# Key and query products of the memory attention: two matmuls per weight block in place of three, sums made by ScalarE and VectorE

## The chip, the cores and the metric

The kernel runs on one core of a Trainium2 chip. The metric is the time of one execution on the device in microseconds (us); three runs of the kernel before were timed. A profile is one more execution, recorded by the hardware profiler. The engines are named as in the profile: PE is TensorE (PEld its weight loads), ACT is ScalarE, DVE is VectorE, POOL is GpSimd and SP is SyncE, which issues most of the transfers.

## What is computed

Two transformer blocks run one after the other on 256 tokens of width 1024, all in float32. The first block mixes three branches (gated linear attention, pooling, a masked attention), then a feed-forward network of inner width 2816. The second block has a feed-forward network, a mixer of two attentions, an attention on a memory of 256 rows, and a second feed-forward network. The change touches the attention on the memory:

```python
def memory_cross_attention(h, mem_n, w_q, w_kv, w_o):
    b, s, _ = h.shape
    q = (h @ w_q).reshape(b, s, MEM_HEADS, MEM_HEAD_DIM) * (MEM_HEAD_DIM ** -0.5)
    k, v = jnp.split(mem_n @ w_kv, 2, axis=-1)
    k = k.reshape(b, -1, MEM_HEADS, MEM_HEAD_DIM)
    v = v.reshape(b, -1, MEM_HEADS, MEM_HEAD_DIM)
    p = jax.nn.softmax(jnp.einsum('bshd,bmhd->bhsm', q, k).astype(jnp.float32), axis=-1)
    o = jnp.einsum('bhsm,bmhd->bshd', p.astype(v.dtype), v).reshape(b, s, D_MODEL)
    return o @ w_o
```

It has 4 heads of width 256. `h` and `mem_n` are the tokens and the memory after an RMS normalisation with a gain; `mem_n @ w_kv` doesn't depend on the tokens.

## The kernel before

**Products in parts.** Every weight is split into an upper part, rounded to the format that TensorE multiplies in one pass (fp32r), and a lower part, the rest; so are the features. A product is the sum of three: upper weights by upper features, lower weights by upper features, upper weights by lower features. The normalisation's factor per token is left out of the features and multiplied onto the product afterwards.

**Units.** All weights lie in one stream, cut into 355 units of 128 x 1024 values (512 KB each, `unit_plan`, line 103). SP fetches a unit into one of four buffers `raw` (`fetch`, called by `split` in `sync`), ScalarE writes its upper part (`whi` or `whi_b`, line 1348), VectorE its lower part (`wlo` or `wlo_b`, line 1698), and TensorE multiplies it (`unit`, from line 849). There are four slots for the parts, so ScalarE waits until the unit four before is multiplied, and SP fetches unit u + 4 when the lower part of unit u is done. The split runs two units ahead of the multiplication (`AHEAD`).

**The order.** `order` (line 311) writes one list of steps by hand: split, unit, end of a product, a step of a side task. Each engine runs down the same list and takes its own part of each step, in order, waiting on semaphores for the others. So an operation that waits holds up everything behind it on its engine.

**Kinds of products.** `PRODUCTS` (line 278) gives each product a kind. Kind "a" has the features as the stationary operand and 512 weight columns moving. Kind "b" (lines 894 to 903) has a 128x128 weight block stationary and 256 tokens moving: three matmuls of 256 columns per block, all into the same 256 columns of a bank, so two blocks of columns share a bank. Kind "d" (lines 904 to 911), used by the feed-forward networks, also has the weights stationary, but the upper block meets upper and lower features at once, 512 moving columns that fill a bank, and the lower block meets the upper features and is added to the bank's first half. Per block there are two matmuls, and the bank's two halves have to be added afterwards. In the feed-forward networks ScalarE copies the second halves of two banks to SBUF (`out_gu`, line 1422) and VectorE adds them to the first halves (line 1861), scales by the tokens' factor (line 1869) and goes on.

**The products that change.** The memory's keys are `mkv0` and `mkv1`, 512 columns each, four units each, kind "b", into two banks each. VectorE scales them at their end by `kept` (line 1768) into `ckT`, one product of 512 columns per bank. `mkv0` stands between the first block's mixer and its feed-forward network, `mkv1` between that network and the memory's values `mkv2` and `mkv3` (kind "a"). In both the transposes and splits of the next normalised features (`new1_0`, `new1_1`, `new2_0`, `new2_1`) lie ahead of the third and the fourth unit, on TensorE (line 955), ScalarE (lines 1363 and 1364) and VectorE (line 1711). Behind them comes the root of the next normalisation (`rest1`, `rest2`): VectorE sums the squares (line 1735), POOL takes the root, VectorE refines it (lines 1723 to 1729) and makes a diagonal (line 1743).

The queries are `cq0` to `cq3`, one product per head, 256 columns, two units, kind "b", one bank each, scaled by `kept` into `cqT` (line 1771, two instructions per head). `cq0` and `cq1` are woven, unit by unit. After each product a side task of four steps is started (`mem0` to `mem3`): scores on TensorE (line 1279), their maxima on VectorE (lines 2242, 2245), exponentials on ScalarE (line 1594); a step without work except VectorE's normalisation (lines 2248, 2250); transposes on TensorE (line 1288) and a copy on ScalarE; the values on TensorE (line 1298) and the split of the result (lines 1360, 1708). The side task takes one step after each unit. In a woven pair the step of `mem0` stands between the last unit of `cq1` and the end of `cq1`:

```python
            yield "unit", name, j, u
            yield from tick()
            if u == chunks[halves[1]][-1]:
                yield from split_to(u + ahead)
            if j == 2 * n - 1:
                yield "end", name, 0, 0
                if name in then:
                    spawn(then[name])
```

For `cq2` and `cq3` the end stands ahead of the step (`end_first=True`). The scores wait for `ps.out("cq...")`, which `kept` signals. The eight banks of PSUM are two rings of four, one for products ("big") and one for side tasks ("small").

## Time and profile before

| | |
|---|---|
| median of three runs | 1069.23 us (1067.39 to 1070.19) |
| profiled execution, device time | 1069.51 us |
| its span, first to last instruction | 1067.6 us |
| PE busy | 1049.3 us, 98% |
| DVE busy | 765.1 us, 72% |
| ACT busy | 592.8 us, 56% |
| POOL busy | 30.4 us, 3% |
| granted TensorE clock, mean | 0.996 |
| weight units fetched | 355 of 512 KB, 4.1 us from issue to landing |

Busy time of PE is modelled from the starts of matmuls, and matmuls overlap; the distance between starts tells more than their durations. A bracket in a row gives the idle time of the engine just before the instruction, and what ended it.

### The profile page before, as it was taken

What the parts mean: (1) busy time and instruction counts of PE and PEld (TensorE: products, weight loads), DVE (VectorE), ACT (ScalarE), POOL (GpSimd) and SP (SyncE); (2) the same over time, 40 slices, a digit from 0 to 9 for tenths busy, and PEclk for the clock granted to TensorE, in tenths of its full rate; (3) what the DMA queues carried; (4) which work ended last, traced back from release to release, by engine and by line L of the source; (5) the groups of instructions that cost most, each with busy time, mean ns of one, the idle gap of its engine ahead of it and who ended that gap; (6) DMA issues with size and microseconds to landing.
All of it is one profiled execution on the core that took longest, in us unless ns stands there. A gap on an engine that the chain in (4) does not pass through costs nothing.

```text
span 1067.6 us, 16464 instructions
## 1 busy us (share of the span) xinstructions
PE 1049.3 (98%) x6486; PEld 939.9 (88%) x6486; DVE 765.1 (72%) x1299; ACT 592.8 (56%) x974; POOL 30.4 (3%) x49
## 2 busy tenths in 40 slices
PE   9999999999999999999999999999999999999997
PEld 8898878899999989899898899888788988999986
DVE  5787665978888855678787555867777557888854
ACT  6643575556555644555565446546645446555642
POOL 0000500000000000000000002000000000000000
PEclk9999999999999999999999999999999999999999
DMA  8655546666666765677787669433465344666662
GB/s 282 232 176 168 195 154 204 226 199 188 204 203 198 243 191 175 217 267 210 257 267 223 185 211 326 152 114 124 138 244 191 119 157 161 200 205 204 215 198 81
DMA packets 63816, 210.91 MB, mean 198 GB/s; under 512 B 7451, under 2 KB 14803, under 8 KB 62844
## 3 DMA queue, kind: packets, MB, share of 16 engines
q1 hardware_dynamic: 63452, 209.57, 60.4%
q8 instruction: 51, 0.84, 0.3%
q10 hardware_dynamic: 288, 0.29, 0.1%
q14 instruction: 25, 0.20, 0.1%
HBM read 206.41 MB, written 5.27 MB: 198 GB/s over the span
## 4 chain that ended last, share of the span: by engine, by line
PE 81%; DVE 8%; ACT 4%; DMA 4%; issue 1%; SPq 1%; POOL 0%; POOLq 0%; DVEq 0%; ACTq 0%
PE ps L908 20%; PE ps L891 12%; PE ps L893 11%; PE ps L892 11%; PE ps L910 10%; PE ps L899 3%; PE ps L902 3%; PE ps L901 3%; DMA raw<-in_wflat 3%; DVE wlo L1698 2%; DVE wlo_b L1698 1%; PE ps L955 1%; ACT whi L1348 1%; PE ps L1088 1%; DMA x<-in_x 1%
## 5 line engine op out<-in xcount | busy, mean ns | idle before, releaser
L908 PE MATMUL ps<-hT,whi_b 128*128 128x512 f32 x1056 | 348.4, 384 | 2.8 <-DVE hT L1711 2.6
L910 PE MATMUL ps<-hT,wlo_b 128*128 128x256 f32 x1056 | 288.6, 273 | 0.0
L1698 DVE TENSOR_TENSOR wlo<-raw,whi 128x1024 fp32r<-128x1024 f32 x176 | 215.3, 1236 | 94.7 <-ACT whi L1348 94.1
L1698 DVE TENSOR_TENSOR wlo_b<-raw,whi_b 128x1024 fp32r<-128x1024 f32 (+1 forms) x186 | 220.0, 1190 | 33.4 <-ACT whi_b L1348 32.8
L1348 ACT ACTIVATE whi<-raw 128x1024 fp32r<-128x1024 f32 x176 | 181.9, 1054 | 101.8 <-PE ps L893 74.7
L908 PEld LDWEIGHTS ps<-hT,whi_b 128*128 128x128 f32 x1056 | 200.3, 190 | 32.3 <-DVE hT L1711 2.8
L1348 ACT ACTIVATE whi_b<-raw 128x1024 fp32r<-128x1024 f32 (+1 forms) x186 | 188.4, 1024 | 28.7 <-PE ps L893 13.7
L910 PEld LDWEIGHTS ps<-hT,wlo_b 128*128 128x128 f32 x1056 | 203.5, 193 | 0.0
L1422 ACT ACTIVATE f_small_part<-ps 128x512 f32<-128x512 f32 x66 | 39.5, 599 | 139.7 <-PE ps L910 139.7
L891 PE MATMUL ps<-whi,hT 128*128 128x512 f32 (+1 forms) x256 | 99.0, 387 | 1.2 <-DVE wlo L1698 1.0
L891 PE MATMUL ps<-whi,f_hid_hi 128*128 128x512 f32 x256 | 97.1, 379 | 0.0
L892 PE MATMUL ps<-wlo,f_hid_hi 128*128 128x512 f32 x256 | 97.0, 379 | 0.0
L893 PE MATMUL ps<-whi,f_hid_lo 128*128 128x512 f32 x256 | 97.0, 379 | 0.0
L892 PE MATMUL ps<-wlo,hT 128*128 128x512 f32 (+1 forms) x256 | 95.4, 372 | 0.0
L893 PE MATMUL ps<-whi,hT 128*128 128x512 f32 (+1 forms) x256 | 95.4, 372 | 0.0
L899 PE MATMUL ps<-hT,whi_b 128*128 128x256 f32 x288 | 81.4, 283 | 0.3 <-DVE wlo_b L1698 0.3
L902 PE MATMUL ps<-hT,whi_b 128*128 128x256 f32 x288 | 79.2, 275 | 0.0
L901 PE MATMUL ps<-hT,wlo_b 128*128 128x256 f32 x288 | 79.2, 275 | 0.0
L1861 DVE TENSOR_TENSOR f_sg<-ps,f_small_part 128x256 f32<-128x256 f32 x66 | 32.0, 484 | 56.3 <-ACT f_small_part L1422 56.3
L891 PEld LDWEIGHTS ps<-whi,hT 128*128 128x128 f32 x256 | 48.4, 189 | 12.3 <-issue 4.0
L899 PEld LDWEIGHTS ps<-hT,whi_b 128*128 128x128 f32 x288 | 55.2, 192 | 2.5 <-issue 1.4
L901 PEld LDWEIGHTS ps<-hT,wlo_b 128*128 128x128 f32 x288 | 55.2, 192 | 0.2
(350 smaller groups left out, 1621.9 us busy)
## 6 DMA issues: line engine op xcount, KB each, us to landing
raw<-in_wflat SPq DMA_DIRECT2D x355, 512.0 KB, 4.1
wide<-scratch SPq DMA_DIRECT2D x1, 2048.0 KB, 10.7
m_w<-in_cmp_k_w SPq DMA_DIRECT2D x4, 512.0 KB, 6.3
m_w<-in_cmp_v_w SPq DMA_DIRECT2D x4, 512.0 KB, 5.5
m_alibi<-in_c_alibi SPq DMA_DIRECT2D x1, 1536.0 KB, 7.3
m_xT<-in_xT SPq DMA_DIRECT2D x4, 256.0 KB, 5.6
x<-in_x SPq DMA_DIRECT2D x2, 512.0 KB, 8.7
m_memT<-in_memT SPq DMA_DIRECT2D x1, 1024.0 KB, 6.5
```

What stands on the lines that cost most here:

```text
L891: e.matmul(o, xh, in_turn(hi[:, k, :]), start=first and k == 0, stop=False)
L892: e.matmul(o, xh, in_turn(lo[:, k, :]), start=False, stop=False)
L893: r = e.matmul(o, xl, in_turn(hi[:, k, :]), start=False, stop=last and k == kt - 1)
L899: e.matmul(o, hi[:, k, c], in_turn(xs.h(k0 + k)), start=first and k == 0 and f % 2 == 0, stop=False, skip_group_check=True)
L901: e.matmul(o, lo[:, k, c], in_turn(xs.h(k0 + k)), start=False, stop=False, skip_group_check=True)
L902: r = e.matmul(o, hi[:, k, c], in_turn(xs.l(k0 + k)), start=False, stop=last and k == kt - 1, skip_group_check=True)
L908: e.matmul(o[:, :], hi[:, k, c], xs.hl(k0 + k), start=first and k == 0, stop=False, skip_group_check=True)
L910: r = e.matmul(o[:, 0:256], lo[:, k, c], in_turn(xs.h(k0 + k)), start=False, stop=last and k == kt - 1, skip_group_check=True)
L1348: e.activation(slot(whi, u)[:, w], raw[u % NRAW][:, w], ACT.Copy).then_inc(*w_hi.did(u, c))
L1422: e.activation(small_part[:, :, :], psum[:, b:b + 2, 256:512], ACT.Copy).then_inc(*hid_s.did(i, c))
L1698: e.tensor_tensor(slot(wlo, u)[:, w], raw[u % NRAW][:, w], slot(whi, u)[:, w].bitcast(F32), ALU.subtract).then_inc(*w_lo.did(u, c))
L1861: e.tensor_tensor(o, ps.tile(name, j)[:, 0:256].rearrange("p (b a) -> p a b", a=2), small_part[:, j, :].rearrange("p (b a) -> p a b", a=2) ...
```

## The change

- `mkv0` and `mkv1` are cut into halves of 256 columns (`mkv0a`, `mkv0b`, `mkv1a`, `mkv1b`) of two units each, and these and `cq0` to `cq3` become kind "d": two matmuls per block. Each half and each head takes two banks. The number and size of the units stay.
- The memory's features `n4_hi` and `n4_lo` become one tile `n4`, at the same addresses, so that one moving operand can run over both.
- At the end of each of these products ScalarE copies the second halves of both banks to `ckT` or `cqT` (`second_parts`, new).
- VectorE then adds the banks' first halves onto that, in place, bank by bank, and scales the sum by the tokens' factor, in place (`summed`, new, for `kept`): one product of 512 columns for the keys, two of 256 with the factor 1/16 for a head. A new semaphore tells that the scaling is done; the scores and the store of the keys wait for it.
- The transposes of the next features move with the third and fourth unit of `mkv0` and `mkv1`, which are now the units of the second half; the end of the first half lies ahead of them.

```diff
@@ memory(n)
-        add(f"mkv{n}", "mem_w_kv_2", _cols((512 * n, 512 * n + 512)), D)
+        for part, a, b in ((("a", 0, 256), ("b", 256, 512)) if n < 2 else (("", 0, 512),)):
+            add(f"mkv{n}{part}", "mem_w_kv_2", _cols((512 * n + a, 512 * n + b)), D)
@@ PRODUCTS
-            "vsw": ("a", "n3"), "mkv0": ("b", "n4"), "mkv1": ("b", "n4"), "mkv2": ("a", "n4"), "mkv3": ("a", "n4"),
-            **{f"cq{h}": ("b", "n5") for h in range(4)}}
+            "vsw": ("a", "n3"), **{f"mkv{n}{part}": ("d", "n4") for n in range(2) for part in "ab"}, "mkv2": ("a", "n4"), "mkv3": ("a", "n4"),
+            **{f"cq{h}": ("d", "n5") for h in range(4)}}
@@ order
-    yield from product("mkv0", {2: lambda: do("new1_0"), 3: lambda: do("new1_1")})
+    yield from product("mkv0a")
+    yield from product("mkv0b", {0: lambda: do("new1_0"), 1: lambda: do("new1_1")})
...
-    yield from product("mkv1", {2: lambda: do("new2_0"), 3: lambda: do("new2_1")})
+    yield from product("mkv1a")
+    yield from product("mkv1b", {0: lambda: do("new2_0"), 1: lambda: do("new2_1")})
@@ build
-        n4_hi, n4_lo = (m1.new(n, [128, 8, T], F32R, off=n4_off + 8192 * i) for i, n in enumerate(("n4_hi", "n4_lo")))
+        n4 = m1.new("n4", [128, 2, 8, T], F32R, off=n4_off)
+        n4_hi, n4_lo = n4[:, 0], n4[:, 1]
...
+        part_s, kept_v = signal("second_parts"), signal("sums_scaled")
...
-        parts["n4"] = Split(n4_hi, n4_lo, 0, on_lower("n4"))
+        parts["n4"] = Split(n4_hi, n4_lo, 0, on_lower("n4"), both=n4)
@@ mem_head, TensorE
-                q.wait_ge(*ps.out(f"cq{h}", 0))
+                q.wait_ge(*kept_v.at(f"cq{h}"))
@@ scalar
+            def second_parts(name, out):
+                b = ps.first(name, 0)
+                q.wait_ge(*used.at(ends[name]))
+                e.activation(out.rearrange("p i (a j) -> p i a j", a=2),
+                             psum[:, b:b + 2, 256:512].rearrange("p i (j a) -> p i a j", a=2), ACT.Copy).then_inc(*part_s.did(name))
...
+                for i in range(2):
+                    ended[f"mkv{n}{'ab'[i]}"] = lambda n=n, i=i: second_parts(f"mkv{n}{'ab'[i]}", ckT[:, 4 * n + 2 * i:4 * n + 2 * i + 2, :])
...
+            for h in range(4):
+                ended[f"cq{h}"] = lambda h=h: second_parts(f"cq{h}", cqT[:, 2 * h:2 * h + 2, :])
@@ vector
+            def summed(name, out, scale=1.0):
+
+                m = norm_of(name)
+                q.wait_ge(*used.at(ends[name]))
+                q.wait_ge(*part_s.at(name))
+                for i in range(2):
+                    o = out[:, i, :].rearrange("p (a j) -> p a j", a=2)
+                    e.tensor_tensor(o, ps.tile(name, i)[:, 0:256].rearrange("p (j a) -> p a j", a=2), o, ALU.add).then_inc(*ps.emptied(name, i))
+                q.wait_ge(*ps.out("across", m.i))
+                if scale == 1.0:
+                    for i in range(2):
+                        q.wait_ge(*ps.out(name, i))
+                    e.tensor_tensor(out, out, m.rT[:, :].unsqueeze(1).to_broadcast([128, 2, T]), ALU.mult).then_inc(*kept_v.did(name))
+                else:
+                    for i in range(2):
+                        q.wait_ge(*ps.out(name, i))
+                        r = e.scalar_tensor_tensor(out=out[:, i, :], in0=out[:, i, :], scalar=scale, in1=m.rT[:, :], op0=ALU.mult,
+                                                   op1=ALU.mult)
+                    r.then_inc(*kept_v.did(name))
...
-                ended[f"mkv{n}"] = lambda n=n: kept(f"mkv{n}", ckT[:, 4 * n:4 * n + 4, :])
+                for i in range(2):
+                    ended[f"mkv{n}{'ab'[i]}"] = lambda n=n, i=i: summed(f"mkv{n}{'ab'[i]}", ckT[:, 4 * n + 2 * i:4 * n + 2 * i + 2, :])
...
-                ended[f"cq{h}"] = lambda h=h: kept(f"cq{h}", cqT[:, 2 * h:2 * h + 2, :], 1.0 / 16, 1)
+                ended[f"cq{h}"] = lambda h=h: summed(f"cq{h}", cqT[:, 2 * h:2 * h + 2, :], 1.0 / 16)
@@ sync, put_by
-                        q.wait_ge(*ps.out(f"mkv{n}", i))
+                        q.wait_ge(*kept_v.at(f"mkv{n}{'ab'[i]}"))
```

## Rows read from the trace of the kernel before

**Rows 1.** The page's first part: busy time, share of the span, instructions.

```profile
PE 1049.3 (98%) x6486; PEld 939.9 (88%) x6486; DVE 765.1 (72%) x1299; ACT 592.8 (56%) x974; POOL 30.4 (3%) x49
```

**Rows 2.** Groups by line and shape: busy us, mean ns, idle before, releaser.

```profile
L908 PE MATMUL ps<-hT,whi_b 128*128 128x512 f32 x1056 | 348.4, 384 | 2.8 <-DVE hT L1711 2.6 <-DVE wlo_b L1698 0.3
...
L910 PE MATMUL ps<-hT,wlo_b 128*128 128x256 f32 x1056 | 288.6, 273 | 0.0
...
L1813 DVE TENSOR_TENSOR m_mixed<-m_mixed,m_mtmp 128x512 f32<-128x512 f32 x8 | 5.5, 692 | 0.3
...
L902 PE MATMUL ps<-m_n_lo,whi_b 128*128 128x256 f32 x64 | 17.6, 275 | 0.0
```

**Rows 3.** Timeline of TensorE, 243 to 254 us: start, us, instruction.

```profile
243.09 0.28 PE L899 MATMUL ps<-m_n_hi,whi_b 128*128 128x256 f32 x1
...
245.43 0.38 PE L908 MATMUL ps<-hT,whi_b 128*128 128x512 f32 x1
...
253.95 0.38 PE L908 MATMUL ps<-hT,whi_b 128*128 128x512 f32 x1
```

**Rows 4.** Timeline of ScalarE, then VectorE, 267 to 269 us, first feed-forward.

```profile
267.12 0.60 ACT L1422 ACTIVATE f_small_part<-ps 128x512 f32<-128x512 f32 x1 [2.14 <-PE ps L910]
...
267.62 1.05 ACT L1348 ACTIVATE whi_b<-raw 128x1024 fp32r<-128x1024 f32 x1
...
267.85 0.49 DVE L1861 TENSOR_TENSOR f_sg<-ps,f_small_part 128x256 f32<-128x256 f32 x1 [0.94 <-ACT f_small_part L1422]
...
268.25 0.44 DVE L1861 TENSOR_TENSOR f_hh<-ps,f_small_part 128x256 f32<-128x256 f32 x1
...
268.69 1.23 DVE L1698 TENSOR_TENSOR wlo_b<-raw,whi_b 128x1024 fp32r<-128x1024 f32 x1
```

**Rows 5.** Timeline of VectorE and TensorE around the end of mkv0.

```profile
246.43 1.28 DVE L1768 TENSOR_TENSOR m_ckT<-ps,rT 128x512 f32<-128x512 f32 x2
...
248.25 1.23 DVE L1698 TENSOR_TENSOR wlo_b<-raw,whi_b 128x1024 fp32r<-128x1024 f32 x1 [0.54 <-ACT whi_b L1348]
...
251.82 1.22 DVE L1698 TENSOR_TENSOR wlo_b<-raw,whi_b 128x1024 fp32r<-128x1024 f32 x1
...
253.29 0.38 PE L908 MATMUL ps<-hT,whi_b 128*128 128x512 f32 x1
```

**Rows 6.** Timeline of VectorE and TensorE after mkv1.

```profile
433.67 1.23 DVE L1698 TENSOR_TENSOR wlo<-raw,whi 128x1024 fp32r<-128x1024 f32 x1 [0.53 <-ACT whi L1348]
...
437.25 1.22 DVE L1698 TENSOR_TENSOR wlo<-raw,whi 128x1024 fp32r<-128x1024 f32 x1
...
438.63 0.38 PE L891 MATMUL ps<-whi,m_n_hi 128*128 128x512 f32 x1
```

**Rows 7.** Timeline of VectorE, ScalarE and TensorE at the scores of heads 0 and 1.

```profile
836.37 0.75 DVE L1771 SCALAR_TENSOR_TENSOR cm_cqT<-ps,rT 128x256 f32<-128x256 f32 x2
...
836.50 0.47 ACT L1594 ACTIVATE cm_cP<-ps,sm 128x256 f32<-128x256 f32 x1 [5.59 <-DVE sm L2245]
...
837.41 1.05 ACT L1348 ACTIVATE whi_b<-raw 128x1024 fp32r<-128x1024 f32 x1
...
838.05 1.89 PE L1279 MATMUL ps<-m_ckT,cm_cqT 128*128 128x256 f32 x8
```

**Rows 8.** Timeline of VectorE and TensorE at the end of cq3.

```profile
854.70 0.69 DVE L1708 TENSOR_TENSOR cm_oT_lo<-ps,cm_oT_hi 128x512 fp32r<-128x512 f32 x1 [0.22 <-ACT cm_oT_hi L1360]
...
855.50 0.69 DVE L2250 TENSOR_TENSOR cm_cP<-cm_cP,sm 128x512 f32<-128x512 f32 x1
...
856.46 0.60 PE L1288 MATMUL ps<-cst,cm_cP 128*128 128x128 f32 x4
```

**Rows 9.** Timeline of TensorE at the start of the last feed-forward network.

```profile
887.84 0.45 PE L908 MATMUL ps<-hT,whi_b 128*128 128x512 f32 x1 [2.56 <-DVE hT L1711]
```

**Rows 10.** Stretches: length, busy us of PE, PEld, DVE, ACT, POOL, then PEclk, DMA.

```profile
210.00:211.00 1.00, 0.23 (x2) 0.20 (x2) 1.00 (x2) 0.19 (x1) 0.00 (x0) 1.00 0.06 25
...
880.00:892.00 12.00, 9.44 (x47) 8.05 (x46) 9.01 (x20) 7.57 (x17) 0.89 (x2) 0.86 0.55 200
```

## The prediction

> **What bounds the kernel now.** I read the page's busy shares first. TensorE is busy for 98% of the span [rows 1], so only a matmul that starts sooner, or a wait put in front of one, can move the end. Then the groups by line and shape, for what one instruction takes [rows 2]; but matmuls overlap, so their means don't add up to time. What counts is the distance between starts, in the timeline [rows 3]: a unit of the old form starts its second block of three products at 243.09 and its last seven blocks end at 245.43, where the first product of the next stage starts, so a block of three 256-column products takes 2.34 / 7 = 0.334 us. From there to 253.95 lie 26 blocks of the new form (one 512-column, one 256-column): 8.52 / 26 = 0.328 us. Last I read VectorE and ScalarE around the three places of the change, since both run in program order and feed TensorE: which of their steps lands just ahead of the matmul that needs it.
>
> **Part 1, the products.** 64 blocks of mkv0 and mkv1 and 64 of the four cq change form. 128 x (0.334 - 0.328) = 0.8 us, taken as 0.9 with the rounding of the starts; 0.056 us for a unit of 8 blocks. The durations would say something else: 3 x 275 ns against 384 + 273 ns [rows 2], 168 ns a block; that is overlap counted twice and comes back as a rival. The Trainium skill (TensorE: Matmul & The Clock Gate, section "Wait — 56ns, not 53.3ns?") gives start to start as columns over 2.4 GHz plus about 2.5 ns; by that the new form saves only that fixed part, 2.5 ns a block, 0.3 us in all. By that rule the sum below would be some 0.4 us higher; the trace's old block is slower than the rule and the row decides.
>
> **Part 2, the second halves.** Eight ScalarE copies of 128x512 are added. The nearest row is the same copy of the feed-forward stage: 0.60 us, with 0.50 from its start at 267.12 to the next operation, and 0.13 from its end to VectorE's add [rows 4]. The new one reads its bank with a stride of two, which the trace doesn't show for ScalarE; bounds 0.5 (the row's distance) and 1.2 (the stride halves the rate). I take 0.60, because VectorE's adds of the same row read the bank with that stride at no visible price.
>
> **Part 3, the adds and the scaling.** Per product VectorE makes two 256-column adds: starts 267.85 and 268.25, next operation at 268.69, so 0.84 us [rows 4]. Then the scaling on SBUF. For mkv it is one 512-column product, nearest row 0.69 us [rows 2]; operations behind one another overlap by up to 0.09 (0.49 us long, 0.40 apart [rows 4]) and the wait on the add gives a little back, so I take 0.65. A half of mkv then costs 1.49 us on VectorE where the old scaling took 1.28 for a whole one [rows 5]. For cq the two scaled products stay (0.75 us for two [rows 7]) and the adds come on top. In all VectorE gets 16 x 0.42 = 6.7 us more and ScalarE 8 x 0.60 = 4.8; both have idle time [rows 1], so what counts is where.
>
> **Place 1, mkv0.** VectorE updates x, splits weights and features, makes the old scaling at 246.43 and then has its one wait of this stretch, 0.54 us, so that the split of the next unit starts at 248.25 [rows 5]. The new order puts the first half's 1.49 us in ahead of the first feature split and 1.49 us in place of the old scaling: the split starts at 246.43 + 1.49 + 1.49 = 249.41, 1.16 us later. Behind that split in VectorE's queue stand the sum of squares, the wait for POOL's root, the diagonal, and then the split of the feed-forward's fourth unit at 251.82; all move by 1.16, to 252.98, and that split (1.22 us long, with 0.06 to reach TensorE) is ready at 254.26. TensorE wants it at 253.29 [rows 5]. Lateness 0.97, call it **1.0 us**. The 0.2 us that mkv0's products save don't help: the late chain starts from x's update, which the change doesn't move. The earlier steps (feature splits, first three units) come out level or up to 0.1 us late by the same shift, and are swallowed in this wait. ScalarE's copies stand before the splits of units that aren't due yet, and the queue of weight loads on SP moves with the splits, four units ahead; cover is some 2 us, and without it each late load would cost its own delay.
>
> **Place 2, mkv1.** The same order of work with nearly the same wait (0.53 us before 433.67), so the same 1.16: the split behind the root moves from 437.25 to 438.41 and is ready 1.28 later, at 439.69 [rows 6]. TensorE wants its unit at 438.63. **1.1 us.** Here the memory values' products follow, whose units are shorter, so the slack was smaller from the start.
>
> **Place 3, the heads.** The step order decides. TensorE multiplies cq1's last unit, then scores head 0; on ScalarE the step of head 0 (its exponentials) comes before the end of cq1. So cq1's copy can't start before the exponentials are done. These wait for the peaks until 836.50 and let the next operation in at 837.41 [rows 7]; the saving of one unit makes that 837.35. Then 0.60 copy, 0.13 to VectorE, 0.84 adds, 0.77 scaling, 0.06 to TensorE: cq1 is ready at 839.75. Behind VectorE's wait for that copy stands the split of cq3's first unit, due only two units later. Before, VectorE scaled it at 836.37, while ScalarE was still at the exponentials, and TensorE took head 1's scores at 838.05 without waiting [rows 7]. Late by 1.7 us against before (TensorE itself stands 1.8 us, as it arrives 0.12 earlier). Three more units save 0.17. For head 3's product VectorE makes its adds ahead of head 2's normalisation, which ended at 855.50 + 0.69 = 856.19, 0.27 us before TensorE's transposes at 856.46 [rows 8]: 0.84 us more, less the 0.22 that VectorE waited there at 854.70, less 0.21 of the slack (0.06 is the way to TensorE), 0.4 us late. Heads 0 and 2 come out covered: their copies find ScalarE free, and a whole unit of 2.6 us lies before their scores. Place 3: 1.7 - 0.17 + 0.4 = **1.9 us**. That each head takes two banks instead of one costs nothing while the adds empty a pair some 3 us before its next use; without that cover TensorE would wait for the adds, 0.84 us.
>
> **Sum.** 1.0 + 1.1 + 1.9 = +4.0 us; the products' gain is inside these, except where a wait swallows it. The profiled execution took 1069.51 us (span 1067.6, 1.9 around it), 0.28 above the median of the three runs. 1073.5 against that execution, **1073.2 us** against the median, 0.37% slower. Bounds: 2.8 if a second step is 0.2 us shorter than the rows say (it counts twice in places 1 and 2, once or twice in place 3), and 5.2 if the copy takes 1.2 (0.6 more in place 3, and 0.3 in each of the others, where VectorE would be there only 0.3 us after the copy as the row has it).
>
> **Rivals.**
> *The clock falls.* TensorE's longest wait of the trace in a dense stretch is 2.56 us [rows 9], and the granted clock of that stretch is 0.86: for a while the lower of the two levels, 1.2 in place of 2.4 GHz, which is 0.14 x 12 = 1.7 us lost [rows 10]. A stop with only 0.23 us of matmuls in one microsecond left it at 1.00 [rows 10]. The new stop of 1.8 us at head 1 lies between. The Trainium skill (the same page, "HAM oscillation — how this bites in real kernels") says that idle gaps return the clock to its lower level; the trace agrees for 2.56 us. If it falls: +5.7, 1074.9 us.
> *The feeding places are covered.* VectorE's part in places 1 and 2 has 1.2 us of lateness against slacks of 0.2 to 0.3 us; if the in-place adds and products on SBUF overlap better than the PSUM rows, so that a product's second step costs 0.9 us and not 1.49, both splits arrive in time. For it: operands out of the bank are the dearer ones. Against: the SBUF-only rows are no shorter [rows 2]. Then only place 3 is left, less the gain of mkv: 1.9 - 0.4 = +1.5, 1070.7 us.
> *Not slower: all waits are hidden.* If besides that ScalarE reaches cq1's copy before head 0's exponentials, head 1's scores wait for nothing. The point from which it decides is 836.5: a copy issued ahead of it is free, one behind it costs the whole chain. Then only the gain is left: -0.9, 1068.3 us. Against it: the written order has the step of head 0 ahead of cq1's end.
> *Durations are what counts.* 128 x 168 ns = 21.5 us faster, 1047.7 us. Against it: starts of 0.334 us for what the durations call 0.825.
>
> **How the numbers follow.** Forecast 0.50, clock 0.18, feeding covered 0.20, all hidden 0.09, durations 0.03. About 0.3% (3.2 us) is what a measurement of this kernel can tell from no change, and the three runs of before spread nearly as far. Of the forecast some four fifths lie above 3.2 us (its bounds begin at 2.8): slower 0.40 + 0.18 = 0.58; faster is the durations' case, 0.03; the same is the rest, 0.39. The range leaves out the all-hidden and the durations' case and a few per cent at each end: from 1069.9 (0.8 under the covered case, for the spread of the runs) to 1076.0 (1.1 above the clock's case, for a slower copy).
>
> **What would show it.** Right: TensorE waits of about 1 us for a weight split in the second chunk of the first feed-forward and at mkv2's last unit; a wait of 1.7 to 1.9 us ahead of head 1's scores, whose releaser is VectorE's scaling of cq1; ScalarE's copy for cq1 directly behind head 0's exponentials; block distance 0.328 us in all changed products. Wrong: block distance in the changed products above 0.334 us (operands of the memory's features slower), a copy far over 0.6 us, stalls at other heads, or a span that falls by more than 1 us.

## The result

The changed kernel takes 1073.03 us (median of 8 executions, 1070.73 to 1073.68) against 1069.35 us of the kernel before (8 executions): a ratio of 1.0028, 95% interval 1.0017 to 1.0039. The forecast was 1073.2 us, within 1069.9 to 1076.0. In a second comparison the ratio was 1.0036, 1.0023 to 1.0049. So the change costs some 3 to 4 us. The total came out near the forecast; of its terms one was missing and several were a little off, and the sum hid that.

The page of the changed kernel, first part, columns as in [rows 1]:

```profile
PE 1050.7 (98%) x6358; PEld 937.0 (87%) x6358; DVE 771.4 (72%) x1315; ACT 596.7 (56%) x982; POOL 30.6 (3%) x49
```

There are 128 matmuls fewer, as 128 blocks went from three products to two, yet TensorE is not less busy; VectorE got 6.3 us more and ScalarE 3.9 us. TensorE's waits in the changed kernel (line, releaser: us in total, times, longest) show where the end moved:

```profile
PE ps L896 <- DVE wlo L1713: 2.6, 6, 0.8
...
PE ps L1284 <- DVE cm_cqT L1806: 1.4, 1, 1.4
PE ps L913 <- DVE wlo_b L1713: 1.2, 3, 0.6
```

The second is new: head 1's scores wait for the scaled sums of cq1. The other two groups stood at 1.6 us in 4 waits and at 0.3 in one before; what came to them most is the weight splits of mkv2 (0.71) and of the first feed-forward network (0.57). Place 1, the first feed-forward, in the timelines of VectorE, then TensorE (start, us, instruction), answers to [rows 5]:

```profile
248.19 0.75 DVE L1797 TENSOR_TENSOR m_ckT<-ps,m_ckT 128x256 f32<-128x256 f32 x2
249.04 0.69 DVE L1802 TENSOR_TENSOR m_ckT<-m_ckT,rT 128x512 f32<-128x512 f32 x1
249.65 1.22 DVE L1713 TENSOR_TENSOR wlo_b<-raw,whi_b 128x1024 fp32r<-128x1024 f32 x1
...
253.21 1.22 DVE L1713 TENSOR_TENSOR wlo_b<-raw,whi_b 128x1024 fp32r<-128x1024 f32 x1
...
253.65 0.27 PE L915 MATMUL ps<-hT,wlo_b 128*128 128x256 f32 x1
254.49 0.48 PE L913 MATMUL ps<-hT,whi_b 128*128 128x512 f32 x1 [0.57 <-DVE wlo_b L1713]
```

The adds and the scaling fill the place of VectorE's old idle 0.54 us, the split behind them starts at 249.65 instead of 248.25, the one behind the root at 253.21 instead of 251.82, and TensorE stands for it. The bracket counts from the modelled end of a matmul; from start to start TensorE loses 0.73 us here (0.84 in place of 0.11) and 0.10 more at the product that had waited. A further 0.3 us stands at the network's first product. Place 2, behind mkv1, in the same two timelines, answers to [rows 6]:

```profile
436.09 1.22 DVE L1713 TENSOR_TENSOR wlo<-raw,whi 128x1024 fp32r<-128x1024 f32 x1
...
439.65 3.49 DVE L1713 TENSOR_TENSOR wlo<-raw,whi 128x1024 fp32r<-128x1024 f32 x3
...
440.92 0.48 PE L896 MATMUL ps<-whi,m_n 128*128 128x512 f32 x1 [0.71 <-DVE wlo L1713]
```

Place 3, the heads, in the timelines of ScalarE, VectorE and TensorE, answers to [rows 7]:

```profile
839.07 0.46 ACT L1605 ACTIVATE cm_cP<-ps,sm 128x256 f32<-128x256 f32 x1
...
839.52 0.59 ACT L1398 ACTIVATE cm_cqT<-ps 128x512 f32<-128x512 f32 x1
...
840.21 0.76 DVE L1797 TENSOR_TENSOR cm_cqT<-ps,cm_cqT 128x256 f32<-128x256 f32 x2 [1.64 <-ACT cm_cqT L1398]
840.88 0.75 DVE L1806 SCALAR_TENSOR_TENSOR cm_cqT<-cm_cqT,rT 128x256 f32<-128x256 f32 x2
...
841.69 1.56 PE L1284 MATMUL ps<-m_ckT,cm_cqT 128*128 128x256 f32 x6 [1.44 <-DVE cm_cqT L1806]
```

cq1's copy starts directly behind head 0's exponentials, VectorE has stood 1.64 us for it, and TensorE 1.44 us for VectorE. What these waits cost is read from the distance between two instructions of TensorE that both kernels have. The table gives, for stretches between such marks (their times in the first trace of the kernel before), by how much the stretch is longer than there, in us. "Again" is a second trace of the same kernel; the other columns are the experiments of the next section.

| stretch | what ends it | before again | changed | changed again | e1 | e2 | e3 | e8 | e4 | e5 | e6 |
|---|---|---|---|---|---|---|---|---|---|---|---|
| 0 to 241.88 | transposes within mkv0 | 0.11 | 0.21 | 0.23 | 0.19 | 0.33 | -0.32 | 1.70 | 1.72 | 0.56 | 0.48 |
| to 255.91 | root, first feed-forward | 0.00 | 1.10 | 1.09 | 1.09 | 0.38 | 0.38 | -0.06 | 0.00 | 1.09 | -0.06 |
| to 427.30 | transposes within mkv1 | 0.00 | -0.06 | -0.06 | -0.06 | -0.06 | -0.06 | -0.06 | 0.00 | -0.06 | -0.06 |
| to 441.22 | root, behind mkv2 | 0.00 | 1.15 | 1.15 | 1.16 | 0.47 | 0.47 | -0.06 | 0.00 | 1.16 | -0.02 |
| to 638.85 | root, second mixer | 0.39 | 0.66 | 0.10 | 0.31 | -0.02 | 0.28 | 0.17 | 0.40 | 0.11 | 0.09 |
| to 794.76 | transposes of y | 0.06 | -0.83 | -0.83 | -0.83 | -0.82 | -0.82 | -0.81 | -0.70 | -0.82 | -0.52 |
| to 833.64 | head 0's scores | -0.02 | -0.13 | -0.13 | -0.14 | -0.14 | -0.13 | -0.13 | -0.14 | 0.00 | -0.13 |
| to 838.05 | head 1's scores | 0.00 | 1.54 | 1.54 | -0.06 | 1.54 | -0.06 | -0.06 | 1.53 | 0.00 | -0.06 |
| to 847.74 | head 2's scores | 0.00 | -0.02 | -0.02 | -0.05 | -0.02 | -0.04 | -0.05 | -0.02 | 0.00 | -0.12 |
| to 856.90 | head 3's scores | 0.00 | 0.20 | 0.20 | 0.20 | 0.19 | 0.20 | 0.19 | 0.20 | 0.00 | -0.06 |
| 884.24 to 897.44 | start of the last feed-forward | -1.67 | -0.01 | -0.01 | -1.67 | -1.67 | -1.67 | 0.00 | -0.05 | -0.01 | -1.68 |
| 0 to the end | | -1.14 | 3.80 | 3.23 | 0.14 | 0.16 | -1.77 | 0.83 | 2.95 | 2.04 | -2.14 |

Stretches not listed differ by 0.02 or less. Three lines (the first, the one to 638.85 and the one at the last feed-forward) differ between two traces of the same kernel; the others repeat to 0.06 us, those of the changed kernel to 0.01. Without these three lines the change's own price is 1.10 - 0.06 + 1.15 - 0.83 - 0.13 + 1.54 - 0.02 + 0.20 = 2.95 us, a ratio of 1.0028, which is what the first comparison measured.

### The profile page after: what moved, and what is told of

Its sections match the earlier page's. It is cut to its first block, busy times and chain, and to the rows that moved or that the text cites. A ratio compares the mean times of both kernels' runs of the same rounds, so it can differ in the third digit from the quotient of the medians.

```text
span 1071.4 us, 16232 instructions
## 1 busy us (share of the span) xinstructions
PE 1050.7 (98%) x6358; PEld 937.0 (87%) x6358; DVE 771.4 (72%) x1315; ACT 596.7 (56%) x982; POOL 30.6 (3%) x49
## 4 chain that ended last, share of the span: by engine, by line
PE 77%; DVE 12%; ACT 4%; DMA 4%; issue 2%; SPq 1%; POOL 0%; POOLq 0%; DVEq 0%; ACTq 0%
PE ps L913 20%; PE ps L896 11%; PE ps L898 11%; PE ps L897 11%; PE ps L915 10%; DMA raw<-in_wflat 3%; DVE wlo L1713 2%; PE ps L904 2%; PE ps L906 2%; PE ps L907 2%; DVE wlo_b L1713 2%; ACT whi L1353 1%; PE ps L1093 1%; DMA x<-in_x 1%; PE ps L1008 1%
## 5 line engine op out<-in xcount | busy, mean ns | idle before, releaser
L913 PE MATMUL ps<-hT,whi_b 128*128 128x512 f32 x1120 | 371.1, 385 | 3.9 <-DVE hT L1726 2.5
L913 PEld LDWEIGHTS ps<-hT,whi_b 128*128 128x128 f32 x1120 | 212.8, 190 | 35.8 <-DVE hT L1726 2.8
L915 PEld LDWEIGHTS ps<-hT,wlo_b 128*128 128x128 f32 x1120 | 216.4, 193 | 0.1
L904 PE MATMUL ps<-hT,whi_b 128*128 128x256 f32 x224 | 62.9, 281 | 0.3 <-DVE wlo_b L1713 0.3
L907 PE MATMUL ps<-hT,whi_b 128*128 128x256 f32 x224 | 61.7, 276 | 0.0
L896 PEld LDWEIGHTS ps<-whi,f_hid_hi 128*128 128x128 f32 x256 | 48.5, 190 | 6.7
L898 PEld LDWEIGHTS ps<-whi,f_hid_lo 128*128 128x128 f32 x256 | 48.5, 190 | 6.7
```

The lines of the kernel that those rows point to most:

```text
L896: e.matmul(o, xh, in_turn(hi[:, k, :]), start=first and k == 0, stop=False)
L898: r = e.matmul(o, xl, in_turn(hi[:, k, :]), start=False, stop=last and k == kt - 1)
L904: e.matmul(o, hi[:, k, c], in_turn(xs.h(k0 + k)), start=first and k == 0 and f % 2 == 0, stop=False, skip_group_check=True)
L907: r = e.matmul(o, hi[:, k, c], in_turn(xs.l(k0 + k)), start=False, stop=last and k == kt - 1, skip_group_check=True)
L913: e.matmul(o[:, :], hi[:, k, c], xs.hl(k0 + k), start=first and k == 0, stop=False, skip_group_check=True)
L915: r = e.matmul(o[:, 0:256], lo[:, k, c], in_turn(xs.h(k0 + k)), start=False, stop=last and k == kt - 1, skip_group_check=True)
```

## Experiments: where the price is made

The theory of the forecast: VectorE's adds and scaling ahead of the weight splits make places 1 and 2, and the order of ScalarE's program (cq1's copy behind head 0's exponentials) makes place 3. The rivals: ScalarE's copies delay the splits; the chain of copy, adds and scaling is too long wherever it stands; one common loss stretches the whole run.

**e1, the order alone.** In the interleaved loop over cq0 and cq1:

```diff
             yield "unit", name, j, u
+            if name == "cq1" and j == 2 * n - 1:
+                yield "end", name, 0, 0
             yield from tick()
...
             if j == 2 * n - 1:
-                yield "end", name, 0, 0
+                if name != "cq1":
+                    yield "end", name, 0, 0
```

> The changed kernel with one move: the end of the product cq1 (ScalarE's copy, VectorE's adds and scaling) stands ahead of head 0's softmax steps in both engines' programs, instead of behind them; the work is the same, instruction for instruction. Theory (program order: the copy of 0.59 us waited behind head 0's exponentials, not for its product): the copy starts within 0.3 us of the end of cq1's product, the scaled sums are there before TensorE is done with head 0's scores and the next unit, the 1.44 us wait of head 1's scores is gone, and the time falls by 1.4 us against the change (head 0's peaks may come up to 0.7 us later, which nobody waits for). That is +2.3 us against the kernel before, a ratio of 1.0021. Rival (the work itself is too long: copy, two adds and scaling are some 2.1 us behind the product, wherever they stand): a wait of 0.7 to 1.4 us stays ahead of head 1's scores, or moves to head 0's, and the time falls by less than 0.7 us.

Measured: 1.0012 (1.0003 to 1.0022); its own price by the table is 1.31 us, 1.0012. In the timelines of ScalarE, VectorE and TensorE of this run the copy starts ahead of head 0's exponentials, and head 1's scores follow the last product without a wait:

```profile
835.56 0.60 ACT L1401 ACTIVATE cm_cqT<-ps 128x512 f32<-128x512 f32 x1 [1.82 <-PE ps L918]
...
836.26 0.75 DVE L1800 TENSOR_TENSOR cm_cqT<-ps,cm_cqT 128x256 f32<-128x256 f32 x2 [0.19 <-ACT cm_cqT L1401]
836.93 0.75 DVE L1809 SCALAR_TENSOR_TENSOR cm_cqT<-cm_cqT,rT 128x256 f32<-128x256 f32 x2
...
839.71 1.46 PE L1287 MATMUL ps<-m_ckT,cm_cqT 128*128 128x256 f32 x6
```

The stretch to head 1 goes from +1.54 to -0.06. The same work costs nothing there once its place in the program is earlier; the rival of the long chain falls. Head 0's peaks are taken 0.3 us later behind its scores than in the changed kernel, and nobody waits for that. The 0.20 on the way from head 2 to head 3 stays: that is cq3's adds ahead of head 2's normalisation, not cq1's order (in e6, without adds, the stretch is at -0.06).

**e2, the scaling later.** The adds stay at the ends; the scaling goes to steps of its own:

```diff
-    yield from ffn(0)
+    yield from ffn(0, later={4: {0: lambda: do("scale0a")}, 6: {0: lambda: do("scale0b")}})
...
-                self.rT = rTs[i % 2]
+                self.rT = rT4 if i == 4 else rTs[i % 2]
```

> The changed kernel with the scaling of the four memory key halves (512 columns, 0.61 us each on VectorE) taken from the end of each half to chunks 4 and 6 of the first FFN and chunks 3 and 4 of the second, where VectorE has idle time; norm 4's root across the partitions gets its own buffer for it, and the write to DRAM of the keys moves from chunk 1 to chunk 5 of the second FFN. ScalarE's copies and the adds stay where they are. Theory (VectorE's work ahead of the weight splits is what TensorE waits for, 0.57 us in the first FFN and 0.71 us in mkv2): both waits shrink by 0.6 us or more, and the time falls by 1.2 to 1.9 us against the change, to +1.8 to +2.5 us against the kernel before (1.0017 to 1.0023). Rival (ScalarE's four copies, in front of the upper halves of the next units, are what makes the splits late): both waits stay within 0.2 us of 0.57 and 0.71, and the time moves by less than 0.4 us. Second rival (what leaves the ends comes back in the FFN chunks): new waits at chunks 4 and 6 and at 3 and 4, and the same time.

Measured: 1.0009 (0.9999 to 1.0020). The two places fall from 1.10 and 1.15 to 0.38 and 0.47, so 1.4 us are gained, and the moved scalings cause no new wait: the stretches to 427.30 and 638.85 are no longer than in the changed kernel. TensorE's waits there shrink by 0.39 (0.57 to 0.18) and 0.45, a little less than the 0.6 asked for. So VectorE's work is the larger cause, but the first rival has a part of the truth: what is left is ScalarE's copy. The second has none. In the timelines of ScalarE and VectorE:

```profile
247.49 0.57 ACT L1400 ACTIVATE m_ckT<-ps 128x512 f32<-128x512 f32 x1
247.97 2.01 ACT L1355 ACTIVATE whi_b<-raw 128x1024 fp32r<-128x1024 f32 x2
...
248.17 0.76 DVE L1799 TENSOR_TENSOR m_ckT<-ps,m_ckT 128x256 f32<-128x256 f32 x2 [0.60 <-ACT m_ckT L1400]
249.04 1.22 DVE L1715 TENSOR_TENSOR wlo_b<-raw,whi_b 128x1024 fp32r<-128x1024 f32 x1
```

The split at 249.04 starts when ScalarE's first upper half is there (247.97 and 1.05 us, the length of one of the two), and that stands behind the copy. Before, the upper half began directly behind the squares, and the split started at 248.25 [rows 5]. ScalarE's timeline there:

```profile
247.16 2.00 ACT L1348 ACTIVATE whi_b<-raw 128x1024 fp32r<-128x1024 f32 x2
```

Two engines were late by nearly the same amount, so repairing one leaves the other.

**e3, both moves.**

> The two moves of the runs before it together: the end of cq1 ahead of head 0's softmax steps, and the scaling of the memory key halves in FFN chunks where VectorE is idle. Theory (the two repairs touch separate places, so they add): no wait ahead of head 1's scores, and the starts of the first FFN and of mkv2 lose 0.4 and 0.5 us against the kernel before, as with the later scaling alone; from the two traces 0.4 + 0.5 + 0.2 (head 2's normalisation behind cq3's adds) less the gain of the query products 0.1 to 0.3: +0.8 to +1.0 us against the kernel before, a ratio of 1.0008. Rival (they feed on one another: with cq1 early the next late thing shows up, at head 0's peaks or at co): +1.5 us or more, with a new wait between 838 and 884 us.

Measured: 1.0000 (0.9989 to 1.0011); own price by the table -0.06 us. The places add as the theory says (0.38, 0.47, and -0.06 at head 1), and no new wait appears between 838 and 884 us. The expected +0.8 to +1.0 us left out the 0.8 us to 794.76, which is no repair of these moves (below).

**e8, the squares behind.** On top of e3, the last two squares of the next norm go behind the second half's copy and the next upper half:

```diff
-    yield from ffn(0, later={4:
+    yield from ffn(0, {0: lambda: do("squares1")}, {4:
...
-        yield from product(f"mkv{n}")
+        yield from product(f"mkv{n}", {0: lambda: do("squares2")} if n == 2 else {})
```

> The two moves together (cq1's end early, the key halves scaled in FFN chunks) and a third: on ScalarE the last two squares of the norm that follows each of mkv0 and mkv1 go behind the copy of the second half and behind the next weight split, instead of ahead of both. It rests on what the run with the later scaling left at the two places: there the copy of the second half starts at 247.49, behind the squares, VectorE idles 0.60 us for it, and the next split and the root follow 0.8 us later than in the kernel before. Theory (that copy's 0.57 us in ScalarE's queue is what is left of the two places): the remaining 0.4 and 0.5 us go, the sums of squares are taken at the kernel before's time within 0.3 us, and the time is 0 to -0.7 us against the kernel before, a ratio of 0.9994 to 1.0000. Rival (the later squares make the root later by as much as the earlier split wins): +0.5 to +1.2 us, with a wait behind the root of 0.3 us or more at either place.

Measured: 0.9995 (0.9986 to 1.0005). Places 1 and 2 are gone (-0.06 and -0.06). ScalarE's and VectorE's timelines:

```profile
247.27 0.60 ACT L1403 ACTIVATE m_ckT<-ps 128x512 f32<-128x512 f32 x1
247.76 1.05 ACT L1358 ACTIVATE whi_b<-raw 128x1024 fp32r<-128x1024 f32 x1
...
248.85 0.74 DVE L1805 TENSOR_TENSOR m_ckT<-ps,m_ckT 128x256 f32<-128x256 f32 x2
249.52 1.21 DVE L1721 TENSOR_TENSOR wlo_b<-raw,whi_b 128x1024 fp32r<-128x1024 f32 x1
250.65 0.15 DVE L1758 TENSOR_TENSOR stat<-stat 128x2 f32<-128x2 f32 x1
```

This run is 1.70 us behind the first trace of before at that point (the first line of the table), so the split starts 0.4 us earlier than there, relative to TensorE, and the sum of squares at 250.65 too: 249.39 + 1.70 would be 251.09. In the kernel before, VectorE's timeline has it at

```profile
249.39 0.15 DVE L1735 TENSOR_TENSOR stat<-stat 128x2 f32<-128x2 f32 x1
```

This version is faster than the changed kernel by some 3.5 to 4.4 us (0.9995 against 1.0028 and 1.0036; 4.0 by the table). Against the kernel before it is 0.5 us ahead, with 1.0000 inside the interval: not told apart.

**e4 and e5, one half of the change each.** e4 takes the new form, the copies and the adds for cq0 to cq3 alone (the first pair of lines), e5 for mkv0 and mkv1 alone (the second):

```diff
-**{f"mkv{n}{part}": ("d", "n4") for n in range(2) for part in "ab"},
+"mkv0": ("b", "n4"), "mkv1": ("b", "n4"),
...
-**{f"cq{h}": ("d", "n5") for h in range(4)}}
+**{f"cq{h}": ("b", "n5") for h in range(4)}}
```

> The change in the query products (cq0 to cq3) alone; the memory key products mkv0 and mkv1 are as in the kernel before. Theory (three separate places, whose prices add): only the place at the heads is left, +1.55 us against the kernel before, a ratio of 1.0014, with the wait ahead of head 1's scores at 1.4 us, and stages ahead of 800 us as in the kernel before within 0.3 us. Rival (a loss that is common to the whole run, such as a clock that is a little lower, or where TensorE's waits fall against the loads): the time stays near the change's +3.7 us, or falls out of the sum with the run of the key products alone by over 1 us.

> The change in the memory key products (mkv0 and mkv1) alone; the query products are as in the kernel before. Theory (three separate places, whose prices add): the places in the first FFN and in mkv2 are left, 0.93 and 0.99 us, with up to 0.3 us more from the weights' other cutting into units; +1.9 to +2.2 us against the kernel before, a ratio of 1.0018 to 1.0021, and from the query products to the heads the kernel before's waits. Rival (common to the whole run): near +3.7 us, or out of the sum with the run of the query products alone by over 1 us.

Measured: e4 1.0016 (1.0005 to 1.0028), e5 1.0011 (1.0002 to 1.0020). That their sum, 0.0027, is near the 0.0028 of the whole says little, as the intervals are that wide and both halves have the gain ahead of 794.76. What decides is the table: each has exactly the places of its own half, to 0.01 us, and 0.00 at those of the other. The rival of a common loss falls. Two things were missed: e5 came under the expected 1.0018 to 1.0021, and e4's stretch to 794.76 is 0.70 shorter, although all the work that it changes comes behind 794 us. The ratios of e1 and e2 came under the expected ones too, by 0.0009 and by 0.0008 or more: these started from the medians' 3.7 us and didn't have the 0.8 us at 794.76 (below).

**e6, the products alone.** VectorE scales the first bank half straight out of PSUM; no copies, no adds:

```diff
             def second_parts(name, out):
...
+                pass
...
-                    e.tensor_tensor(o, ps.tile(name, i)[:, 0:256].rearrange("p (j a) -> p a j", a=2), o, ALU.add)
+                    e.tensor_tensor(o, p2, w, ALU.mult)
```

> The new products on TensorE alone: no copies on ScalarE and no adds on VectorE; VectorE scales the first bank halves straight out of PSUM into the keys and queries, so the product of the upper weights with the features' lower part is left out of them. Theory (TensorE's gain is 128 blocks of 0.006 to 0.007 us, and every loss comes from the copies and adds): -0.9 us against the kernel before in the four products, up to +0.3 us back where two short scalings more stand ahead of the splits; no wait over 0.3 us at the first FFN, mkv2 or head 1 that the kernel before doesn't have; a ratio of 0.9991 to 0.9997. Rival (the form itself costs: other units of the weights, four banks held at once, other loads): +0.5 us or more with waits in the products or at f0gu0 and f0gu1.

Measured: 0.9994 (0.9985 to 1.0003). No place costs anything: -0.06 and -0.02 at the feeding places, -0.13 - 0.06 - 0.12 - 0.06 = -0.37 over the four cq. The four cq give the forecast's 0.4 us. mkv0 and mkv1 give 0.14 between the marks where 0.4 was forecast. A part lies ahead of the first mark, and a part is lost at the transposes within the products. In the timeline of TensorE of the kernel before:

```profile
238.30 1.06 PE L955 MATMUL ps<-cst,x 128*128 128x128 f32 x8
239.12 0.36 PE L899 MATMUL ps<-m_n_hi,whi_b 128*128 128x256 f32 x1
```

In the timelines of VectorE and TensorE of this run:

```profile
237.78 2.74 DVE L1864 SCALAR_TENSOR_TENSOR x<-m_fb,sm,x 128x512 f32<-128x512 f32 x4
238.73 1.17 PE L960 MATMUL ps<-cst,x 128*128 128x128 f32 x8
239.66 0.46 PE L913 MATMUL ps<-m_n,whi_b 128*128 128x512 f32 x1
```

The eight transposes take 0.93 us to the next product where they took 0.82: TensorE comes to them 0.95 us behind the start of VectorE's update of x instead of 1.07 (237.23 before), and stands within them for that update. The unit behind them, up to the next transposes, takes 2.70 us instead of 2.76 (to 242.36, and to 241.88 before), so the blocks themselves save what was forecast. The total gain is nearer to 0.5 than to 0.9 us; the other 0.52 in this run is again the stretch to 794.76.

## Experiments: what else moved

**before_again and after_again.** Nothing is changed in either.

> The kernel before once more, unchanged, for what one execution has that another has not. Three things in the traces so far aren't where the change is: the wait for a DMA ahead of 683 us (0.99 us in the kernel before, 0.2 to 0.3 in all five others), the first weights at 20 us (0 to 1.4 us), and the clock at the start of the last FFN (0.86 in windows of some runs, 1.00 in others, 1.7 us). If they are of the execution and not of the kernel: at least two of the three come out otherwise here than in the first trace of the kernel before, and the ratio is 1.0000 within 0.0010. If the 0.99 us are the kernel's own, the wait is there again at 0.8 to 1.1 us, and the kernels with delays upstream of it get up to 0.8 us of these back there.

> The changed kernel once more, unchanged. What is the kernel's must come again: from the marks at 241.9 to 255.9 us +1.1 us against the kernel before, from 427 to 441 us +1.15 us, from cq1's end to head 2's turning +1.7 us, and -0.8 us ahead of 795 us where the kernel before waits for the swapped halves; their sum, +3.1 us, a ratio of 1.0029, is the change's own price. What is the execution's comes otherwise: the first weights at 20 us, up to 0.7 us between 441 and 600 us, and 1.7 us at the start of the last FFN where the clock falls or not. Rival (the trace's sum without the 0.8 us): +3.9 us, a ratio of 1.0036.

The kernel before measured 1.0001 (0.9989 to 1.0012) against itself. Two of the three things came otherwise: the first weights (a wait of 0.27 us at 19 us, none in the first trace), and the last feed-forward, 1.67 us shorter. The third did not: TensorE waits 1.05 us at 683.68 there, as at 683.12 in the first trace (0.99). So that wait is the kernel's own, and the changed kernel is spared 0.83 us of it, in both its traces. The changed kernel's places repeat to 0.01 us. The ratio of after_again, 1.0036, is the rival's number, and the expected 1.0029 lies in its interval (1.0023 to 1.0049) too; the ratio can't decide. The stretch to 794.76, -0.83 in both traces of the changed kernel, decides for a price of 2.95 us.

What stands there: the two halves of m_kvs are swapped by two transfers, and VectorE waits for the second. Timelines of VectorE and TensorE in the kernel before:

```profile
681.86 1.12 DVE L2230 TENSOR_TENSOR m_R<-m_kvx,m_posT 64x240 f32<-64x240 f32 x2 [0.87 <-DMA m_kvx<-m_kvs]
...
683.12 0.64 PE L1147 MATMUL ps<-m_w,m_R 128*32 128x256 f32 x8 [0.99 <-DVE m_R L2230]
```

The transfers' own time there, from issue to landing, in the view of the tile m_kvx:

```profile
DMA to landing us min/median/max: 3.7/4.6/5.5
```

And two queues of the DMA view of the same kernel, 676 to 682 us (packets, MB, share of 16 engines):

```profile
q8 instruction: 1, 0.02, 1.1%
q14 instruction: 1, 0.01, 0.5%
```

The changed kernel has no row of q8 or q14 in the same stretch of its own (679 to 685 us), no wait of VectorE, and this landing:

```profile
DMA to landing us min/median/max: 3.9/4.1/4.3
```

In the kernel before, a packet of 16 KB of queue q8 starts 3.5 us behind the first issue, within the transfer (3.6 in its second trace); in the changed kernel the packets of q8 start 4.1 us ahead of it and 8.0 behind. The page counts 51 such packets before and 50 after, for 2 x 6486 and 2 x 6358 matmuls and weight loads: some 256 instructions each. By this count they are TensorE's program on its way in, and 64 matmuls fewer in mkv0 and mkv1 move them by half a packet. The Trainium skill (Runtime: NRT & Kernel Launch, section "Instruction fetch mechanics") says that an engine fetches blocks of 16 KiB, 256 instructions, over a DMA queue, at a cost that is mostly hidden. The traces agree on the block; the cost shows here, where a block meets a small transfer that someone waits for.

**e9 and e10, the program's length alone.** More of the first matmuls, ones by ones, in the kernel before (e9, below) and in the changed one (e10, with 41 of 56 columns in place of 36 of 64):

```diff
-                for _ in range(20):
-                    e.matmul(banks[7][:, 0:128], ones[:, :], ones[:, :], start=True, stop=True)
+                for _ in range(36):
+                    e.matmul(banks[7][:, 0:64], ones[:, :], ones[:, 0:64], start=True, stop=True)
```

> The kernel before, with its 20 first matmuls (ones by ones, 128 columns, in the idle time before the first weights land) made 36 of 64 columns; nothing else. It tests why VectorE waits 0.87 us at 681 us for the halves swapped by DMA (m_kvx) in the kernel before, in both of its traces (the second transfer lands 6.0 us after the first issue), and not in the changed kernel (4.8 us). Theory (place of an instruction packet): in both traces of before a 16 KB packet of the instruction queue q8 falls 3.5 us behind the issue, into the transfer; the change took 64 matmuls away ahead of it and so moved the packets to 4 us ahead and 8 us behind. 16 two-pass matmuls more, that is 32 passes at 0.111 us of the product around it, move the packet 3.5 us earlier, to about the issue; then the second transfer lands 4.3 to 4.9 us behind the issue, the wait at 683 us is 0.2 instead of 1.0 us, and the time falls by 0.8 us, a ratio of 0.9993. Rival (the wait belongs to the load of the DMA queue by weights, or to where VectorE stands): 5.5 to 6.0 us and a wait of 1.0 us as before, ratio 1.0000.

> The changed kernel, with its 20 first matmuls made 41 of 56 columns; nothing else. The other side of the run before: 21 two-pass matmuls more are 42 passes, 4.7 us at 0.111 us, and move the q8 instruction packet that comes 8.0 us behind the issue of the swapped halves in the changed kernel to 3.3 us behind it. Theory (place of an instruction packet): the second transfer lands 5.3 to 6.0 us behind the issue, VectorE waits 0.2 to 0.9 us for it, TensorE's wait at 685 us grows from 0.2 to 0.3 to 1.0 us, and the time rises by up to 0.8 us against the change, to a ratio of 1.0032 to 1.0036 against the kernel before. Rival: 4.3 to 4.9 us, no wait, ratio 1.0028.

Measured: 1.0082 (1.0068 to 1.0095) and 1.0137 (1.0123 to 1.0152). As times both say nothing on the question, because the matmuls were not free: the mark at 241.88 comes 9.79 us late in e9 and 11.39 in e10. The expectation took 0.111 us for a pass of TensorE. In the kernel before the 40 passes of 128 columns start 0.213 us apart at first and 0.112 from 4 us on, 6.27 us in all; the 72 passes of e9 stay at 0.217 to their end, 15.62 us. The 256-column products behind them start 0.21 us apart until 19.5 us and 0.11 from there. In e9's timeline of TensorE:

```profile
18.90 0.42 PE L876 MATMUL ps<-hT,whi_b 128*128 128x256 f32 x1
19.12 0.42 PE L873 MATMUL ps<-hT,whi_b 128*128 128x256 f32 x1
...
20.01 0.28 PE L873 MATMUL ps<-hT,whi_b 128*128 128x256 f32 x1
20.12 0.28 PE L875 MATMUL ps<-hT,wlo_b 128*128 128x256 f32 x1
```

The same product takes twice as long to the next one, which is the ratio of the clock's two levels, though the profile gives 1.00 as the granted clock there; it gives 1.00 for the slow first passes of the kernel before as well. Why the rate stayed low for so long here was not tried. The stretch to 794.76 can still be read. In e9 it is 0.83 us shorter than in the kernel before, the q8 packet now starts 1.9 us ahead of the issue (5.3 us earlier, not 3.5), q14's 8 KB stay at 3.1 us behind it, and the transfers land so, with no wait of VectorE:

```profile
DMA to landing us min/median/max: 3.7/3.8/3.9
```

That is the theory's case: the place of q8's packet was moved, and with it the kernel before loses its wait of 1.0 us. q14 has no part in it. e10 missed its aim: its packet starts at 7.5 us instead of 3.3, the transfer lands undisturbed (3.6 to 3.9), and it shows nothing on the other side. e4 stays partly open: there the packet does start within the transfer, at 3.0 us, the second half lands 4.8 us behind its issue instead of 5.5, and VectorE waits 0.2 us; whether half a microsecond of the packet's place makes this difference was not tried.

**e7, a longer wait at head 1.** In the changed kernel ScalarE copies cq1's second halves three times more, into a scratch tile, ahead of the copy that counts.

```diff
                 q.wait_ge(*used.at(ends[name]))
+                for _ in range(3 if name == "cq1" else 0):
+                    q.wait_ge(squared.sem, squared.n)
+                    e.activation(junk[:, :].rearrange("p (i t) -> p i t", i=2), psum[:, b:b + 2, 256:512], ACT.Copy).then_inc(*squared.did("again", name, _))
```

> The changed kernel with cq1's 512 second-half columns copied three times more by ScalarE, into a scratch tile, ahead of the copy that counts: TensorE's wait ahead of head 1's scores grows by three copies at 0.55 to 0.6 us, from 1.4 to 3.1 us. It asks of the rival of the forecast, that such a wait takes TensorE's clock down. Theory (the wait itself is all that a standstill here costs): +1.7 us against the change (a ratio of 1.0044 against the kernel before), granted clock 1.00 from 838 to 850 us. Rival (a standstill as long as the one at the start of the last FFN, 2.55 us, behind which the clock fell in the first trace of before and of the change, but not in four others): the granted clock falls below 0.95 in the window behind the wait and the stage up to head 2's turning is another 1 to 2 us longer, +2.7 to +3.7 us against the change.

Measured: 1.0061 (1.0041 to 1.0081). The wait is 3.18 us, the stretch to head 1 goes from +1.54 to +3.28, and then the stretch to head 2, which is -0.02 in the changed kernel, is +1.67. In stretches of this run (columns as in [rows 10]) the clock falls behind the wait:

```profile
842.00:844.00 2.00, 0.00 (x0) 0.00 (x0) 0.76 (x3) 1.97 (x4) 0.00 (x0) 1.00 0.00 0
844.00:846.00 2.00, 1.28 (x4) 1.06 (x5) 1.97 (x5) 0.08 (x1) 0.00 (x0) 0.75 0.00 0
846.00:850.00 4.00, 4.00 (x17) 3.38 (x16) 1.46 (x3) 0.78 (x3) 0.00 (x0) 0.70 0.39 131
```

In the changed kernel it does not, at the wait of 1.44 us; the second row of this fence answers to [rows 10], and the clock falls there as before:

```profile
840.00:842.00 2.00, 0.56 (x3) 0.30 (x2) 1.79 (x5) 1.05 (x2) 0.00 (x0) 1.00 0.00 0
884.00:896.00 12.00, 9.45 (x48) 8.12 (x47) 8.83 (x20) 7.39 (x16) 0.88 (x2) 0.86 0.53 196
```

So the rival's mechanism is real and its price of 1.7 us right; the wait of 1.44 us did not set it off, the one of 3.18 us did in the one trace that has it.

## Why the forecast came out

**Places 1 and 2.** Forecast 1.0 and 1.1; measured 1.10 and 1.15 between the marks. The split behind mkv0 starts 1.40 us later (249.65 against 248.25), 0.2 of which the run had before: 1.2 against the forecast 1.16. A half of mkv on VectorE costs 1.46 to 1.49 us as forecast, though its parts are others: the two adds let the next operation in after 0.67 us, not 0.84, but the scaling waits for the last add to be through and starts 0.85 us behind the first. The sentence that ScalarE's copies stand before splits that aren't due yet was wrong: e2 shows 0.4 and 0.5 us of them. It did no harm to the sum, since VectorE was late by more. The earlier steps came out later than the "level or up to 0.1 us" of the forecast: the network's first product starts 0.35 us behind the last one of mkv0 instead of 0.11 (245.82 against 245.47), as it needs VectorE's feature split. That is swallowed in the later wait, as the forecast says.

**Place 3.** Forecast 1.9; measured 1.54 - 0.13 - 0.02 + 0.20 = 1.59. The mechanism was right in each step, including the one from which the all-hidden rival was to decide, and e1 shows it by moving that step alone. The mis-sized term is the adds. Behind the start of the copy the forecast puts 2.40 us (copy 0.60, way 0.13, adds 0.84, scaling 0.77, way 0.06); the trace has 841.69 - 839.52 = 2.17, of which 0.67 for the adds. At head 2's normalisation the same 0.17 us made 0.4 into 0.20. In the timelines of VectorE and TensorE there, which answer to [rows 8]:

```profile
857.37 0.75 DVE L1797 TENSOR_TENSOR cm_cqT<-ps,cm_cqT 128x256 f32<-128x256 f32 x2
...
859.49 0.69 DVE L2285 TENSOR_TENSOR cm_cP<-cm_cP,sm 128x512 f32<-128x512 f32 x1
...
860.24 0.66 PE L1293 MATMUL ps<-cst,cm_cP 128*128 128x128 f32 x4
```

The copies took 0.57 to 0.60 us; the stride cost nothing, so the upper bound of 1.2 was never near.

**The sum.** 1.10 + 1.15 + 1.59 = 3.84 against 4.0. To it comes a term that the forecast did not have: -0.83 us at the swapped halves, a gain far from the change through the program's length. That makes 2.95 us, with the -0.06 ahead of mkv1, 1 us less than the forecast of +4.0. The medians differ by 3.7 us; the ratios, 1.0028 and 1.0036, stand for 3.0 and 3.8. Part of that is likely how many executions had the clock fall at the last feed-forward: in the second comparison 3 of the 10 of the kernel before have a mean granted clock of 0.998 or more, and none of the 6 of the changed one; those at 0.996 average 1070.47 (5) and 1073.15 us (4), 2.7 us apart. So the places and their mechanism are right, the size is right within what a median can tell, and that the median came within 0.2 us of 1073.2 is luck: the missing gain is smaller than the spread of the executions. One side sum is off: part 1 says that a gain of 0.3 us in the products would put the total 0.4 us higher, but the total counts them only with 0.06 and 0.17 in place 3, so it would be some 0.15.

**The gain of the products.** 0.9 us forecast, about 0.5 shown by e6. The block distance is 0.328 us as forecast, and a unit is 0.06 us shorter, 0.96 for the 16; the rest doesn't reach the end, where a transpose within the products stands for VectorE's update of x. The forecast says so itself of mkv0: the late chain starts from x's update, which the change doesn't move.

**The rivals.** Feeding places covered, and all waits hidden, did not occur; e3 and e8 show that they were a matter of where the steps stand, and e8 is the all-hidden case (-0.9 forecast; own price by the table -1.04, but -0.81 of that is the swapped halves, so the agreement is luck: the products and waits give -0.23). The clock did not fall at head 1; in e7 it fell there, behind a wait of 3.18 us. Durations (1047.7) fell with the block distance.

## What to carry to other kernels

Work that leaves TensorE for an engine that feeds TensorE is priced by what stands behind it in that engine's program, and the cheapest repair is often to move one step (e1: 1.6 us for one line; e2 and e8: places 1 and 2 gone), but look at the second engine that is late by nearly as much before trusting one repair. Measure a change of 0.3% by the distances between instructions that both kernels have, with a second trace of each; places that repeat to 0.01 us are then told apart from the microsecond by which executions differ.

## What the hardware showed that was not expected

- The program on its way in takes part in the DMA traffic. A 16 KB packet of q8 within a transfer of two halves of 128 KB goes with a landing of the second half of 5.5 us (both traces of the kernel before; 4.8 in e4) instead of the 3.8 to 4.3 of the other eleven traces, and with a wait of TensorE of 1.0 us (0.3 in e4, 0.2 in the others); taking matmuls away hundreds of microseconds ahead, or adding some at the start, moves it.
- The granted clock behind the same wait of 2.55 us at the start of the last feed-forward fell in 9 of the 14 traces of this study and not in 5; where it did not, the stretch is 1.67 us shorter. A stretch of the second trace of the kernel before, against 0.86 in [rows 10]:

```profile
880.00:892.00 12.00, 9.45 (x57) 8.29 (x56) 9.24 (x21) 8.84 (x20) 0.89 (x2) 1.00 0.59 213
```

- Behind 1.44 us without matmuls at head 1 the clock never fell (five traces), behind 3.18 us it fell in the one that had it.
